# Hybrid decoder layer on eight cores: the first eight norms by ScalarE and GpSimd, and another order of the first channel blocks

**Profiler page.** How to read it: one execution, slowest core, us unless ns; L and a number is a source line. 1 busy time by engine, 2 the same in 40 slices (tenths; PEclk the granted TensorE clock), 3 DMA queues, 4 the chain that set the end, 5 groups by cost and what they waited for, 6 DMA issues and landing times.

```text
span 1892.6 us, 34091 instructions; the slowest of 8 cores (1874.9 to 1892.6 us)
## 1 busy us (share of the span) xinstructions
PE 1722.5 (91%) x12724; PEld 988.1 (52%) x12886; DVE 747.1 (39%) x1433; ACT 536.6 (28%) x852; POOL 375.6 (20%) x590
## 2 busy tenths in 40 slices
PE   1888889989999999768999999999999999999997
PEld 1445554434444445334445964469545854684473
DVE  2677775538883233376111321123111411241137
ACT  5676453247872065235000000100000000000004
POOL 0211121038882000232020211102110201020100
PEclk9999999999987999888999999999999999999998
DMA  9751354032247974985251644507360744272444
GB/s 218 143 153 41 46 82 76 12 88 90 102 114 151 184 143 90 128 129 79 45 83 36 105 69 70 92 14 115 54 105 7 123 71 70 35 123 45 67 90 189
DMA packets 70495, 173.97 MB, mean 92 GB/s; under 512 B 8480, under 2 KB 17440, under 8 KB 66720
## 3 DMA queue, kind: packets, MB, share of 16 engines
q0 software_dynamic: 53696, 111.24, 37.9%
q1 hardware_dynamic: 15776, 60.40, 10.4%
q10 hardware_dynamic: 864, 0.15, 0.0%
HBM read 263.58 MB, written 21.42 MB: 151 GB/s over the span
## 4 chain that ended last, share of the span: by engine, by line
PE 75%; DVE 8%; issue 6%; DMA 6%; ACT 4%; POOL 0%; DVEq 0%; SPq 0%; ACTq 0%; another core or an unknown queue 0%; POOLq 0%
PE ps L499 64%; PE ps L646 3%; PE ps L658 2%; DMA wd<-w_down 2%; DMA xine<-xpv 2%; DMA wblk<-cmk 1%; DVE cacc L1631 1%; PE ps L514 1%; DVE rden L2011 1%; ACT xn L1130 1%; DVE ymix L1869 1%; DVE yA L1561 1%; DVE h0f L1561 1%; DMA xin<-xo 1%; ACT cacc L1165 1%
## 5 line engine op out<-in xcount | busy, mean ns | idle before, releaser
L499 PE MATMUL ps<-mixT,wg 128*128 128x512 bf16 (+1 forms) x2074 | 342.3, 316 | 3.5 <-DVE mixT L1561 1.4
L499 PE MATMUL ps<-mixT,wu 128*128 128x512 bf16 (+1 forms) x2068 | 342.8, 316 | 2.3
L1522 ACT ACTIVATE sg<-ps 128x512 f32<-128x512 f32 x132 | 62.3, 472 | 859.1 <-PE ps L499 855.5
L1561 DVE TENSOR_TENSOR aT<-sg,ps 128x512 bf16<-128x512 f32 x132 | 70.1, 532 | 565.5 <-PE ps L499 565.0
L499 PE MATMUL ps<-wd,aT 128*128 128x256 bf16 x2432 | 271.0, 273 | 8.9 <-DMA wd<-w_down 5.4
L499 PEld LDWEIGHTS ps<-wd,aT 128*128 128x128 bf16 x2432 | 235.3, 98 | 36.9 <-issue 9.8
L499 PEld LDWEIGHTS ps<-mixT,wg 128*128 128x128 bf16 x2112 | 161.1, 98 | 168.0 <-issue 1.9
L499 PEld LDWEIGHTS ps<-mixT,wu 128*128 128x128 bf16 x2112 | 161.1, 98 | 166.3
L1561 DVE TENSOR_TENSOR resid<-resid,ps 128x256 f32<-128x256 f32 (+1 forms) x344 | 157.4, 464 | 180.1 <-PE ps L499 177.5
L499 PE MATMUL ps<-wblk,mixT 128*128 128x512 bf16 (+1 forms) x563 | 125.3, 380 | 1.2 <-issue 0.7
L2321 POOL DMA_DIRECT2D wg<-w_gate x88 | 47.0, 556 | 370.2 <-PE ps L499 342.4
(11 more groups left out here) (326 smaller groups left out, 1951.9 us busy)
## 6 DMA issues: line engine op xcount, KB each, us to landing
wg<-w_gate POOLq DMA_DIRECT2D x88, 256.0 KB, 8.1
wu<-w_up POOLq DMA_DIRECT2D x88, 256.0 KB, 10.8
wd<-w_down POOLq DMA_DIRECT2D x50, 320.0 KB, 6.0
xin<-xo SPq DMA_DIRECT2D x8, 1024.0 KB, 6.6
h0f<-sssm SPq DMA_DIRECT2D x16, 512.0 KB, 4.6
s_ssm<-h0f SPq DMA_DIRECT2D x16, 512.0 KB, 4.7
wblk<-w_out POOLq DMA_DIRECT2D x16, 512.0 KB, 13.3
xin<-xo SPq DMA_DIRECT2D x32, 256.0 KB, 10.2
```

The source lines that it names most:

```text
L499: i = pe.matmul(out, lhsT=lhs[k], rhs=rhs[k], start=(k == 0), stop=(k == n - 1))
L1522: act.activation(out=sg[k % 2][:, 0:gsz], in_=bank(B.of[('fg', n, c2, gi)])[:, 0:gsz], func=AF.Silu).then_inc(*sig('act.sg', n, c2, gi))
L1561: dve.tensor_tensor(out=out, in0=in0, in1=in1, op=op).then_inc(*sig(*(mark or ('dve.step',))))
```

**Starting point.**

| what | us |
|---|---|
| two timed executions | 1888.3 and 2076.51 (median 1982.4) |
| profiled execution | 1893.68 |
| its span | 1892.6 |
| fastest and slowest core in it | 1874.9 and 1892.6 |
| TensorE matmul busy | 1722.5 (91%) |
| VectorE, ScalarE, GpSimd busy | 747.1, 536.6, 375.6 |
| mean granted TensorE clock, cores | 0.965 to 0.970 |

**Computes.**

```python
def rmsnorm(x, w):
    y = x * lax.rsqrt(jnp.mean(x * x, axis=-1, keepdims=True) + EPS)
    return y * w

def layer(x, pos, ssm0, conv0, kbuf, vbuf, mk, mv, lp):
    h = rmsnorm(x, lp['norm_mix'])
    proj = h @ lp['w_in']                       # z | xbc (1536 channels) | dt | q | k | v
    xbc, conv_new = causal_conv(xbc, conv0, ...)  # width 4, then silu
    y, ssm_new = ssd_scan(xs, dt, a, bm, cm, ssm0)
    att = swa_banded / swa_cached(q, k, v, sinks)
    x = x + concat(gated_norm(y, z), att) @ lp['w_out']
    x = x + cross_attn(rmsnorm(x, lp['norm_x']), mk, mv, lp)
    x = x + ffn(rmsnorm(x, lp['norm_ffn']), lp)   # SwiGLU, 5632 wide
```

**Change tried.** For tiles 0 to 7 the root is no longer a ScalarE Sqrt and a VectorE reciprocal but two GpSimd instructions (mean plus epsilon, then a power of -0.5), as it was for tiles 8 to 16. ScalarE squares and scales each tile in turn, where it squared tile t+1 before it scaled tile t. VectorE does only the eviction of the transposes, without two tiles of delay. One Square of a single column stands ahead of the wait for the first tile. The order becomes five blocks of g 0, five of g 1, then blocks 5 to 7 and 8 to 9 of both; the fifth uses the first chunk of `x1`, which is issued by itself after the root of tile 6, the other three after tile 7. The eviction and the convolution of block 0 stand after tile 5. The transposes of tiles 4 and 5 stand after blocks 0 and 1, those of 6 and 7 after block 3.

```diff
--- before.py
+++ after.py
@@ -413,7 +413,8 @@
 
 
 
-    ORDER = [(g, cc) for cs in (range(4), range(4, 8), range(8, 10)) for g in (0, 1) for cc in cs]
+    ORDER = [(0, cc) for cc in range(5)] + [(1, cc) for cc in range(5)] + [(g, cc) for g in (0, 1) for cc in (5, 6, 7)]
+    ORDER += [(g, cc) for g in (0, 1) for cc in (8, 9)]
     NP = len(ORDER)
     ORDER += [(g, cc) for b in range(3) for g in (2, 3) for cc in range(4 * b, 4 * b + 4)]
     NX = len(ORDER)
@@ -422,10 +423,10 @@
     NA = {7: 8, 8: 9, 10: 10, 12: 11, 14: 12, 16: 13, 18: 14, 20: 15, 22: 16}
 
 
-    XT = {4: (), 5: (0,), 6: (1, 2), 7: (3, 4), 8: (5, 6)}
+    XT = {4: (), 5: (0,), 6: (1, 2), 7: (3,), 8: (4, 5), 9: (6,), 10: (7, 8)}
 
     def by_pool(tag, t):
-        return tag == 'ffn' or (tag == 'in' and t >= 8)
+        return tag in ('in', 'ffn')
 
     def kv_dst(i):
         if i == 9:
@@ -592,8 +593,9 @@
             if n == 0:
                 pe.wait_ge(*at('dve.nT', 'in', 3, 1))
             pe_xb(n, (4 + n,))
-            if n >= 1:
-                pe_norm('in', 3 + n, LO)
+            if n < 2:
+                pe_norm('in', 4 + n, LO)
+        pe_norm('in', 6, LO)
         pe_norm('in', 7, LO)
         for n in range(4, NX):
             g, cc = ORDER[n]
@@ -604,8 +606,10 @@
                 pe.wait_ge(*at(*wsem('dk')))
                 pe_dt('p', hTp, range(8))
                 pe_kv(9)
-            if n in (8, 16):
-                pe.wait_ge(*at(*wsem('x%d' % (n // 8))))
+            if n == 4:
+                pe.wait_ge(*at(XSEM[0], 'x1', 0))
+            if n in (10, 16):
+                pe.wait_ge(*at(*wsem('x1' if n == 10 else 'x2')))
             pe.wait_ge(*at('dve.nT', 'in', 4 * g + 3, 1))
             pe_xb(n)
             for k in XT.get(n, (n - 2,)):
@@ -1221,13 +1225,16 @@
         act.dma_start(out=cw, in_=convw.rearrange("p (a b) -> p a b", a=12)).then_inc(*sig('cst2', by=16))
         for i in range(4):
             act.dma_start(out=hvs[:, i, :], in_=hv[i].partition_broadcast(128)).then_inc(*sig('cst2', *(('all',) if i == 3 else ()), by=16))
+        act.wait_ge(*at('pool.one', 'half'))
+        act.activation(out=nst[:, 0:1], in_=mhalf[:, 0:1], func=AF.Square).then_inc(*sig('act.step', 'warm'))
+        act.wait_ge(*at('act.step', 'warm'))
         act.wait_ge(*at('dve.one', 'const'))
-        for t in range(9):
-            if t < 8:
-                act_norm_a('in', t)
-            if t >= 1:
-                act_norm_b('in', t - 1)
-        act.wait_ge(*at('cst2', 'all'))
+        for t in range(8):
+            act_norm_a('in', t)
+            act_norm_b('in', t)
+            if t == 5:
+                act.wait_ge(*at('cst2', 'all'))
+                act_xb(0)
         for n in range(NX):
             g, cc = ORDER[n]
             m = n - NP
@@ -1247,7 +1254,8 @@
                 act_kv(m - 11)
             if m == 14:
                 act_steps_a('o', 8, 128, 0)
-            act_xb(n)
+            if n > 0:
+                act_xb(n)
             if n >= 1:
                 act_xc(n - 1)
             if m == 4:
@@ -1724,12 +1732,10 @@
         dve.tensor_copy(out=identb, in_=identf).then_inc(*sig('dve.step'))
         dve.memset(eps_t, EPS).then_inc(*sig('dve.one', 'const'))
         for t in range(8):
-            dve_rstd('in', t)
-            if t >= 2:
-                dve_nT('in', t - 2)
-        dve_nT('in', 6)
-        dve_nT('in', 7)
-        dve.wait_ge(*at('cst2', 'all'))
+            dve_nT('in', t)
+            if t == 5:
+                dve.wait_ge(*at('cst2', 'all'))
+                dve_conv(0)
         for n in range(NX):
             m = n - NP
             if n >= 3:
@@ -1771,7 +1777,8 @@
                 dve_vl(1)
             if n - 3 in NA:
                 dve_nT('in', NA[n - 3])
-            dve_conv(n)
+            if n > 0:
+                dve_conv(n)
             if 5 <= m < 12:
                 dve_xw('p', m - 4)
             if n == 5:
@@ -2123,7 +2130,7 @@
         sem = wsem(name)
         src = WB[name][1]
         n = src.shape[2]
-        if name in ('x1', 'x2'):
+        if name == 'x2':
             for c4 in range(4):
                 pool.dma_start(out=dst[:, c4], in_=src[:, c4]).then_inc(*sig(*sem, by=16))
             return
@@ -2225,25 +2232,32 @@
     def pool_front():
         pool.memset(v_tok[:, :, :, 64:65], 1.0).then_inc(*sig('pool.one', 'v'))
         pool.memset(mhalf, -0.5).then_inc(*sig('pool.one', 'half'))
-        for c4 in range(4):
-            if c4 >= 1:
-                t = (1, 3, 4)[c4 - 1]
+        pool.dma_start(out=wxb[0][:, 0], in_=w_xbc[0, :, 0]).then_inc(*sig(XSEM[0], 'x0', 0, by=16))
+        pool.wait_ge(*at('pool.one', 'half'))
+        for t in range(8):
+            if t in (1, 3, 4):
+                c4 = max(1, t - 1)
                 pool.wait_ge(*at('x%d' % t, t))
-            pool.dma_start(out=wxb[0][:, c4], in_=w_xbc[0, :, c4]).then_inc(*sig(XSEM[c4], 'x0', c4, by=16))
-        pool.wait_ge(*at('act.xn', 'in', 6))
-        load_w('x1')
+                pool.dma_start(out=wxb[0][:, c4], in_=w_xbc[0, :, c4]).then_inc(*sig(XSEM[c4], 'x0', c4, by=16))
+            pool_rstd('in', t)
+            if t == 6:
+                pool_h1(0)
+                pool_h2(0)
+                pool.dma_start(out=wxb[1][:, 0], in_=w_xbc[1, :, 0]).then_inc(*sig(XSEM[0], 'x1', 0, by=16))
+        for c4 in range(1, 4):
+            pool.dma_start(out=wxb[1][:, c4], in_=w_xbc[1, :, c4]).then_inc(*sig(*wsem('x1'), by=16))
         for n in range(NX):
             m = n - NP
             cc = ORDER[n][1]
-            pool_h1(n)
+            if n > 0:
+                pool_h1(n)
             if n - 1 in NA:
-                if n - 1 == 7:
-                    pool.wait_ge(*at('pool.one', 'half'))
                 pool_rstd('in', NA[n - 1])
             if m > 0 and m % 8 == 7:
                 for c4 in range(4):
                     pool_cbs(cc - 3 + c4)
-            pool_h2(n)
+            if n > 0:
+                pool_h2(n)
             if m > 0 and m % 8 == 7:
                 for c4 in range(4):
                     pool_sch(cc - 3 + c4)
```

**Estimate beforehand.** The prediction took TensorE (91% busy) to bound the kernel; 11.5 for the second wait + 3 for the own tile's transfer - 1.5 for new convolution waits = 13 off 1890, giving 1877 us, range 1866 to 1889.

**Outcome.** About level: a run takes 0.48% less time than it did.

The change made the kernel faster by about 9 us: 1879.6 us median (1877.24 to 1917.83, 11 runs) against 1888.75 (1885.95 to 2113.57, 10 runs), ratio 0.9952, 95% interval 0.9941 to 0.9963. The profiled execution took 1882.98 us, its cores 1868.2 to 1881.9, at granted clocks of 0.965 to 0.969, as before.

What follows compares the result with a forecast made beforehand.

Steps and rivals of the forecast that it cites:

- the term for the own tile's transfer: At an own tile's 11.52 us transfer wait behind weight loads: earlier issue may give 3 of TensorE's 5 idle us.
- First step: At TensorE's first channel block: tile 3's eviction follows its transposes without reciprocals, start at 38.5 instead of 45.98, 7.5 earlier.
- Second step: At TensorE's wait before the fifth block and the low clock behind: sixth block ends near 66 against 77.5, 11.5 earlier.
- Third step: At an own tile's transfer wait: earlier weight loads may give 3 us; new waits of tighter convolutions take back 1 to 2.
- Fourth step: In the TensorE work behind these waits: it carries the summed gain of 13 us to the kernel's end.
- The way to the other side: At tile 7 or the lone chunk: late transfers, TensorE restarts cold; clock lower by 0.005 costs 9 more: 1897.

**Why the prediction was right, and where it was not.**

**The forecast**: 13 us less, 1877 in a range of 1866 to 1889. Measured: 1879.6, about 9 us less, ratio 0.9952. The mechanism of the start and of the stop ahead of the second half was right; the term for the own tile's transfer was not, and the range hid it.

**The main cause.** The last tile of the previous half reaches `hTp` 6.2 us earlier (its last eviction starts at 60.4 instead of 66.6, mean of the cores). In the kernel before, VectorE's queue held the eviction of tile 3 behind the reciprocal of tile 5 (43.00 on core 4), whose tile was still in transfer. TensorE's first block waited for that eviction, and from its start at 45.98 TensorE ran without a stop through four blocks to the transposes of tiles 6 and 7 at 63.14, so the late start held the last eviction as well. On core 0 of that same kernel tile 5 came early: the reciprocal ran at 36.29, the first block started at 38.9 and the last eviction at 61.1, nearly as with the change. With the roots put back on ScalarE and VectorE in the changed kernel, each reciprocal behind the eviction of the tile before it, the last eviction started at 66.8 and the whole gain was gone (ratio 1.0007). With the same roots on the same engines and each reciprocal ahead of that eviction, it started at 60.5 and the gain was back (0.9962). It is thus the order in VectorE's queue that decides; that GpSimd takes the roots is one way to be rid of the trouble. No run changed that order alone in the kernel before, so the shares of ScalarE's new order and of the one-column Square are not shown. The Trainium skill's page "TensorE: Matmul & The Clock Gate" (section "Architectural detail: the array is 16× 32×32, not 1× 128×128") calls the queues of ScalarE and VectorE strict first-in first-out; the trace agrees: with the roots put back behind the evictions, a reciprocal whose operand was there at 44.71 ran at 49.09, directly behind the eviction ahead of it.

**The second half of the gain** is that five blocks, not four, stand ahead of the second half. With the change's norms and its early convolution but the old order the kernel took 1882.33 us (0.9974): TensorE stopped for 3.64 us and took 9.67 us for the next two blocks at a granted clock of 0.73, where with the change it stopped for 0.35 and took 6.90 at 1.00. So each half is worth some 4 to 5 us. The new order without the new norms was worth nothing (1.0009), in part because its extra weight chunk then came too late.

**First step, the first block starts about 7.5 us earlier**: right in cause. On core 4, whose rows the forecast read, 45.98 became 38.70, 7.3 us; on the mean of the cores 44.8 became 38.9, 5.9 us, not least because core 0 had been early before. The prediction did not add it to the sum, and that was right, as the start counts only through the last eviction: a kernel that started at 40.0 but evicted its last tile at 66.8 gained nothing.

**Second step, TensorE ends the sixth block (block 5) about 11.5 us earlier**, as the stop and the low clock before it go: right, and to size. The first instruction behind that block moved from 77.1 to 65.6, 11.5 us, on the mean of the cores. Tile 7 was scaled by 56.04 on core 4 (57.5 was said).

**Third step, the own tile's wait for its transfer gives 3 us more, and tighter convolutions take back 1 to 2**: this step failed, so that the lead fell where it should have grown to 13. The term that was mis-sized is the 3 us. ScalarE's wait for that tile did shrink from 4.60 to 2.65 us on core 4, but only from 3.5 to 2.9 on the mean of the cores, and the lead over the stretch of that wait grew by 1.1 us: from 9.8 at the first eviction of an own tile (tile 8, 102.6 to 92.8) to 10.9 at the first product with the dt weights, which stands behind all 20 blocks of the previous half (145.4 to 134.5). With the new order and the old norms it grew by 1.0 there too, so no run shows that the earlier weight loads gave it.

The price was 1.7 us, from 11.5 to 9.8, which is within the 1 to 2 of the forecast, but its cause is another than running ahead. With the change TensorE waits 4.17 us in one piece for the scaled tile 8, where before it waited 1.66, 0.67 and 1.30, and it was still 11.5 us ahead when tile 8's transposes began (97.0 to 85.5, mean of the cores). The loss came behind the wait: the transposes took 1.86 us instead of 1.05 at a granted clock of 0.50, and the next block 5.24 instead of 3.62 at 0.69, both at 1.00 before. It came with the order of the blocks and not with the lead. With the new order and the old norms the lead was only 2.4 us behind block 5; the same wait of 4.17 stood there, and by tile 8's eviction the lead was gone (102.7 against 102.6); with the new norms and the old order a lead of 7.0 us became 6.9, behind a wait of 1.31. No run separates the order of the blocks from the places of the silu transposes that changed with it. ScalarE squared tile 8 only at 78.47, between the silus and evictions that came with VectorE's convolutions. With tile 8 taken a block later 3.67 of the 4.17 us came back as two other waits and the time could not be told from the change's (0.9948). With the first convolution not early, tile 8's transposes started at 87.46 instead of 84.40 on core 4.

**Fourth step, the TensorE work behind carries the lead to the end**: nearly. Of 10.9 us at that product 9.6 stood at the start of the feed forward and 8.4 at the end, mean of the cores. About 0.8 was lost at once, around the dt product (10.1 at the first own block). The rest is within what the length of the feed forward alone scatters between executions, and no run isolates it.

**The way to the other side** (tile 7 or the lone chunk late, a cold restart, a lower clock) did not come ahead of the second half: the chunk was there, and the cores' mean clocks stayed between 0.965 and 0.969. A restart at a low clock did come, behind the wait for tile 8.

**What to carry to other kernels.**

Where a small instruction of a chain (a root, a reciprocal) shares a queue with a large one that waits for another engine, look at what stands ahead of it: putting a 0.15 us reciprocal on the wrong side of an eviction cost this kernel its whole gain of 9 us (ratio 1.0007), and on the right side the ratio was 0.9962, which can't be told from the change's 0.9952. Price an earlier start by when the last input of the stage is ready, not by when the first product begins. In the kernel before the two were tied, since the late start itself held up the last input; with the roots put back behind the evictions they came apart. And where a new order of work gathers TensorE's short waits into one, take off what stands behind it: waits of 1.66, 0.67 and 1.30 us became one of 4.17, and the transposes and the block behind it ran at a granted clock of 0.50 and 0.69 instead of 1.00, which took 1.7 of the 11.5 us of lead.

**What the runs showed of the hardware that was not expected.**

- The wait ahead of tile 8's transposes was 4.17 us, to the hundredth, on core 4 of five different kernels (with the change, the new order alone, the roots back in either place, the first convolution not early), though they reached it between 80 and 93 us. All five have the new order of blocks; with the old order it was 1.30 and 1.31. It is set by the order of the work, not by when the stage began.
- One Square ahead of the first tile moved the load of ScalarE's function table off the path: on core 4 it ran for 1.28 us at 4.33, while no tile was there, where it had stood at 14.52, behind the first tile's arrival. It was not needed again before the first silu, while with Sqrt a load of 1.28 us stood there (70.93 before the change). What it is worth in the time no run shows, but it may well count: with the change ScalarE on core 4 waited for no transfer from its first square at 14.03 until tile 7 was scaled at 56.04, and only cores 5 and 6 waited for tile 3 (1.10 and 0.68 us), so that on the other six the first block follows from the first tile's start. The Trainium skill's page "ScalarE: Activation LUTs" (section "What ACT_TABLE_LOAD costs") has about 1283 ns for the load, which the trace shows, and a drain beside it, 2.66 us in all; here the next function followed 1.30 us after a load began (72.13 to 73.43), and the measurement decides.
- GpSimd's power of one element per partition took 0.54 to 0.96 us, against 0.15 for VectorE's reciprocal. ScalarE stood idle about 1.2 us a tile for the root, and this cost nothing that the runs show: with the roots on VectorE, ahead of the evictions, the last eviction started at the same time (60.5 against 60.4). ScalarE then waited for transfers instead (0.83 us for tile 3 and 1.15 for tile 5 on core 4).
